# A two-layer hybrid transformer block: first modulation sums on TensorE, and a new order of work in the mixer

### What is the reference?

```python
cond = jax.nn.silu(c)
h = x
for l in range(DEPTH):
    mod = (cond @ ada_w[l] + ada_b[l]).reshape(bsz, N_MOD, 1, dm)
    sh1, sc1, g1, sh2, sc2, g2, sh3, sc3, g3 = [mod[:, i] for i in range(N_MOD)]
    u = rms_norm(h, norm_g[l, 0]) * (1.0 + sc1) + sh1
    h = h + 0.5 * g1 * swiglu(u, ffn_w_in[l, 0], ffn_w_out[l, 0])
    u = rms_norm(h, norm_g[l, 1]) * (1.0 + sc2) + sh2
    h = h + g2 * hybrid_mixer(u, ...)   # A: banded, 4 heads; B: latent, 4 heads; C: compressed + selected + window, 8 heads
    u = rms_norm(h, norm_g[l, 2]) * (1.0 + sc3) + sh3
    h = h + 0.5 * g3 * swiglu(u, ffn_w_in[l, 1], ffn_w_out[l, 1])
```

### Which lines change?

Opening: `cond` is spread over 32 columns, and TensorE multiplies each piece as it lands (four matmuls of 32 columns each, one for each 32 partitions of one PSUM bank, accumulated over the eight pieces); ScalarE copies the bank out, TensorE transposes it once, and VectorE reads the sums from PSUM. The layer's small weights and the first gate rows are loaded in block 2 of the first FFN instead of ahead of its weights. Mixer: `lat` and `kvgf` are turned ahead of `zk` and `zv`; projection A follows the latent products instead of preceding them; `qb` and `kb` are normed and turned ahead of `qa` and `ka`; the key norms, the compressed scores and the compressed probabilities move later by up to a step. In every attention step ScalarE copies the even head's turned probabilities of unit n-1 ahead of the exponents of unit n.

```diff
 # order of the aux banks
-AUX = [("zk", "dve"), ("zv", "dve"), ("lat", "dve"), ("kvgf", "act"), ("ms0", "dve"), ("ms1", "dve"),
-       ("ms2", "dve"), ("ms3", "dve"), ("uq0", "act"), ("uq1", "act"),
-       ("ukv0", "act"), ("ukv1", "act"), ("gate", "dve"), ("hid", "act"), ("qa", "act"), ("ka", "act"),
-       ("hidt", "act"), ("w2", "act"), ("qb0", "act"), ("qb1", "act"), ("kb0", "act"), ("kb1", "act"), ("kc", "act"),
+AUX = [("lat", "dve"), ("kvgf", "act"), ("zk", "dve"), ("zv", "dve"), ("ms0", "dve"), ("ms1", "dve"),
+       ("ms2", "dve"), ("ms3", "dve"), ("uq0", "act"), ("uq1", "act"), ("ukv0", "act"), ("ukv1", "act"),
+       ("gate", "dve"), ("hid", "act"), ("qb0", "act"), ("qb1", "act"), ("kb0", "act"), ("kb1", "act"),
+       ("hidt", "act"), ("w2", "act"), ("qa", "act"), ("ka", "act"), ("kc", "act"),
        ("cq0", "act"), ...
-        PREP = ["lat", "qa", "qb", "kb", "kc", "cq", "cr", "ck", "cmp"]
+        PREP = ["lat", "qb", "kb", "qa", "kc", "cq", "cr", "ck", "cmp"]
...
 # SyncE
-                    if b == 2 and l and f == 0:
-                        sp.wait_ge(h_ready, norm_at(l - 1, 2, 3))
+                    if b == 2 and f == 0:
+                        if l:
+                            sp.wait_ge(h_ready, norm_at(l - 1, 2, 3))
                         gate_bias(l, 0, 2 * DM)
                         gate_bias(l, 1, 5 * DM)
+                        small_weights(l)
...
-            gate_bias(0, 0, 2 * DM)
-            gate_bias(0, 1, 5 * DM)
...
 # TensorE, opening
-            turn_rows(0, 0)
-            keep_warm(30)
-            pe.wait_ge(acc_ready, 1)
-            for r in range(4):
-                turn_sums(acc, r * 512, r)
+            for k in range(KD):
+                ...
+                for j in range(4):
+                    i = mm(ps[32 * j:32 * j + 32, 2, :], condr[:, k, :], first[k][:, j * 512:(j + 1) * 512],
+                           start=(k == 0), stop=(k == KD - 1), skip_group_check=True)
+                i.then_inc(wide_first if k in (2, 3) else tall_first if k in (4, 5) else ada_used, 1)
+                if k == 3:
+                    turn_rows(0, 0)
+                elif k >= 4:
+                    keep_warm(4)
+            mm(ps[:, 1, :], zb[:, 0:P], zb[:, :], start=True, stop=True).then_inc(acc_sum, 1)
+            keep_warm(6)
+            turn_sums(arow, 0, 3, 1)
 # TensorE, mixer
-                for a, name in enumerate(("zk", "zv")):
-                    turn(l, name, ...)
                 pe.wait_ge(prep, prep_at(l, "lat"))
                 turn(l, "lat", ...)
                 turn(l, "kvgf", ...)
+                for a, name in enumerate(("zk", "zv")):
+                    turn(l, name, ...)
                 pe.wait_ge(accm_ready, l + 1)
                 for r in range(4):
                     turn(l, f"ms{r}", ...)
-                project(l, F_A, 512, 0)
                 ...                       # uq0, uq1, ukv0, ukv1, gate
+                project(l, F_A, 512, 0)
                 ...                       # hid
-                pe.wait_ge(prep, prep_at(l, "qa"))
-                pairs("qa", qa, (0, 1))
-                doubled("ka", kad, 0)
+                for nm, src in (("qb", qb), ("kb", kb)):
+                    pe.wait_ge(prep, prep_at(l, nm))
+                    for g in range(2):
+                        turn(l, f"{nm}{g}", ...)
                 ...                       # hidt, w2
                 project(l, F_CQ, 512, 2)
-                for nm, src in (("qb", qb), ("kb", kb)):
-                    ...
+                pe.wait_ge(prep, prep_at(l, "qa"))
+                pairs("qa", qa, (0, 1))
+                doubled("ka", kad, 0)
...
-                    if n == 3:
+                    if n == 4:
                         pe.wait_ge(prep, prep_at(l, "cmp"))
                         turn(l, "cmpt", ...)
 # ScalarE, attention
                     if n == 2:
                         out_of(l, "cr0", crT[:, 0:2, :])
                         out_of(l, "cr1", crT[:, 2:4, :])
-                        act.wait_ge(cmp_shift, l + 1)
-                        A(csc, csc, ACT.Exp, scale=SC64).then_inc(cmp_exp, 1)
                     for i in range(2):
+                        if i == 0:
+                            turned_probs(n - 1, 0)
                         if n < NU:
                             exponents(n, i)
                         if n == 2 and i == 1:
                             out_of(l, "ks", ckT[:, 0:2, :])
                             out_of(l, "kw", ckT[:, 2:4, :])
-                        if n == 3 and i == 0:
+                            act.wait_ge(cmp_shift, l + 1)
+                            A(csc, csc, ACT.Exp, scale=SC64).then_inc(cmp_exp, 1)
+                        if n == 4 and i == 0:
                             out_of(l, "cmpt", cmpT[:, :, :])
-                        turned_probs(n - 1, i)
+                        if i:
+                            turned_probs(n - 1, i)
 # VectorE, opening: the eight passes, four reductions are gone
-            for k in range(3):
-                first_piece(k)
             scale_rows(0, 0)
-            for k in range(3, KD):
-                first_piece(k)
-            ...
-                sum_parts(r, r).then_inc(mod_red, 1)
-            unit(msum[:, :], 0, 0).then_inc(mod_ready, 1)
+            dve.wait_ge(mod_ps, 4)
+            unit(ps[:, 3, :].rearrange("p (c j r) -> p j c r", c=4, j=4)[:, :, :, 0], 0, 0).then_inc(mod_ready, 1)
 # VectorE, compressed probabilities
-                    link(V.memset(cp, 0.0))
...
-                    link(tt(csc, csc, spread(cst[:, C_VIS:C_VIS + 30]), ALU.mult))
+                    link(tt(over(2), over(2), seen.broadcast_to([P, NT, C_H]), ALU.mult))
+                    V.memset(cp[:, :, :, NCMP:16], 0.0)
 # VectorE, attention
                     if n == 1:
-                        key_ropes(ck)
+                        ck = key_norms()
                     if n == 2:
+                        compressed_scores()
+                    if n == 3:
                         compressed_probs()
...
-                    if n == 0:
-                        ck = key_norms()
                     if n == 1:
-                        compressed_scores()
+                        key_ropes(ck)
```

More of the change, by code:

```diff
@@ L180, in hybrid_kernel @@
         zc = acc[:, 5056:6016].rearrange("p (a m h b) -> p a m h b", a=2, h=2, m=CL // 2)
+        condr = acc[:, 0:KD * 32].rearrange("p (k r) -> p k r", k=KD)
+        arow = acc[:, 512:1024]
         qa = at("qa", [P, NT, A_H, HD], A_MIX + 0)
@@ L260, in hybrid_kernel @@
                              "pv_ready", "o_ready"))
-        s_out = sem("out")
+        s_out, acc_sum = sem("out"), sem("acc_sum")
         chain_s = sem("chain")
@@ L470, in _, with small_weights @@
                     fill_ada(k if k < 2 else k - 4, ADAW, src)
-            gate_bias(0, 0, 2 * DM)
-            gate_bias(0, 1, 5 * DM)
-            def layer(l):
+            def small_weights(l):
                 bc = lambda ap: ap.partition_broadcast(P)
@@ L487, in layer @@
                 sp.dma_start(gw[:, :], c_gate_w[l]).then_inc(s_small, 16)
+            def layer(l):
                 ffn(l, 0)
@@ L640, in down, with turn_sums @@
                          b == 0, b == NB - 1, down_done if parts[-1] == (1, 1) else None, parts)
-            def turn_sums(src, col, bank):
+            def turn_sums(src, col, bank, first=None):
+                if first is not None:
+                    pe.wait_ge(acc_ready, first)
                 for v in range(4):
                     i = tr(ps[:, bank, v * P:(v + 1) * P], src[:, col + v * P:col + (v + 1) * P], ident)
-                i.then_inc(mod_ps, 1)
+                i.then_inc(mod_ps, 1 if first is None else 4)
             def gate_row(col, bank):
@@ L790, in mixer @@
                 pe.wait_ge(pcopy, l * 10 + 4)
-                for a, name in enumerate(("zk", "zv")):
-                    turn(l, name, [(hh * SEQ + t * P, pz[:, t, 2 * a + hh, :, :].rearrange("p d n -> p (d n)"))
-                                   for hh in range(2) for t in range(NT)])
                 pe.wait_ge(prep, prep_at(l, "lat"))
@@ L797, in mixer @@
                      + [(SEQ + t * P, pgf[:, t, :]) for t in range(NT)])
+                for a, name in enumerate(("zk", "zv")):
+                    turn(l, name, [(hh * SEQ + t * P, pz[:, t, 2 * a + hh, :, :].rearrange("p d n -> p (d n)"))
+                                   for hh in range(2) for t in range(NT)])
                 pe.wait_ge(accm_ready, l + 1)
@@ L836, in doubled @@
                                    for b in range(2) for t in range(NT)])
-                pe.wait_ge(prep, prep_at(l, "qa"))
-                pairs("qa", qa, (0, 1))
-                doubled("ka", kad, 0)
+                for nm, src in (("qb", qb), ("kb", kb)):
+                    pe.wait_ge(prep, prep_at(l, nm))
+                    for g in range(2):
```

(76 more changed lines are left out.)

### What did one profiled run look like?

How to read it: one execution, slowest core, us unless ns; L and a number is a source line. 1 busy time by engine, 2 the same in 40 slices (tenths; PEclk the granted TensorE clock), 3 DMA queues, 4 the chain that set the end, 5 groups by cost and what they waited for, 6 DMA issues and landing times.

```text
span 1187.4 us, 13470 instructions
## 1 busy us (share of the span) xinstructions
PE 1098.2 (92%) x5112; PEld 834.1 (70%) x5117; DVE 851.0 (72%) x1545; ACT 461.9 (39%) x795; POOL 25.8 (2%) x30
## 2 busy tenths in 40 slices
PE   2899999988979899999989999999888898999998
PEld 1678887755456588888767888776545666888877
DVE  6877876685988877766477778667678877756544
ACT  2443443211257553443244434322113673534431
POOL 6100000000000000000000000000000000000000
PEclk9999999999989999999999999999999999999999
DMA  9899897655622149887356998964664120976732
GB/s 366 270 385 336 298 339 249 208 167 118 212 72 71 37 173 354 286 291 254 107 180 250 388 327 310 327 218 147 153 213 141 37 71 10 319 234 201 236 117 71
DMA packets 153460, 253.70 MB, mean 214 GB/s; under 512 B 9638, under 2 KB 128052, under 8 KB 145204
## 3 DMA queue, kind: packets, MB, share of 16 engines
q1 hardware_dynamic: 152692, 251.53, 61.7%
q10 hardware_dynamic: 704, 1.30, 0.3%
HBM read 251.76 MB, written 1.05 MB: 213 GB/s over the span
## 4 chain that ended last, share of the span: by engine, by line
PE 73%; DVE 17%; DMA 5%; ACT 2%; issue 2%; SPq 1%; DVEq 0%; ACTq 0%
PE ps L601 11%; PE ps L599 11%; PE ps L600 11%; PE ps L704 7%; PE ps L620 6%; PE ps L624 6%; PE ps L622 6%; PE ps L582 4%; DMA ada<-in_ada_w_dram 4%; PE ps L611 2%; DVE wlo L1371 2%; PE ps L725 1%; PE ps L736 1%; DVE h L1394 1%; DVE sq L1393 1%
## 5 line engine op out<-in xcount | busy, mean ns | idle before, releaser
L599 PE MATMUL ps<-wh,uh 128*128 128x512 f32 x640 | 252.5, 395 | 0.0
L601 PE MATMUL ps<-wlo,uh 128*128 128x512 f32 x640 | 249.5, 390 | 0.0
L600 PE MATMUL ps<-wh,ul 128*128 128x512 f32 x640 | 249.2, 389 | 0.0
L1371 DVE TENSOR_TENSOR wlo<-wide,wh 128x1024 fp32r<-128x1024 f32 x176 | 207.5, 1218 | 11.5 <-ACT wh L991 9.8
L991 ACT CAST wh<-wide 128x1024 fp32r<-128x1024 f32 x176 | 176.0, 1050 | 9.7 <-DMA wide<-in_ffn_w_in_dram 9.7
L1465 DVE TENSOR_TENSOR fa<-fs,ps 128x512 f32<-128x512 f32 x44 | 30.3, 688 | 204.3 <-ACT fs L1021 203.9
L1021 ACT ACTIVATE fs<-ps 128x512 f32<-128x512 f32 x44 | 26.3, 597 | 339.5 <-PE ps L601 325.3
L620 PE MATMUL ps<-th,fh 128*128 128x512 f32 x352 | 140.0, 398 | 0.0
L601 PEld LDWEIGHTS ps<-wlo,uh 128*128 128x128 f32 x640 | 120.1, 188 | 25.5
L624 PE MATMUL ps<-tlo,fh 128*128 128x512 f32 x352 | 137.3, 390 | 0.0
L600 PEld LDWEIGHTS ps<-wh,ul 128*128 128x128 f32 x640 | 120.3, 188 | 24.1
(11 more groups left out here) (280 smaller groups left out, 1243.9 us busy)
## 6 DMA issues: line engine op xcount, KB each, us to landing
wide<-in_ffn_w_in_dram SPq DMA_DIRECT2D x176, 512.0 KB, 5.2
ada<-in_ada_w_dram SPq DMA_DIRECT2D x60, 1024.0 KB, 7.9
tall<-in_ffn_w_out_dram SPq DMA_DIRECT2D x44, 1024.0 KB, 6.4
wide<-in_w_in_dram SPq DMA_DIRECT2D x14, 1024.0 KB, 7.8
tall<-in_w_out_dram SPq DMA_DIRECT2D x8, 1024.0 KB, 7.4
ada<-in_ada_w_dram SPq DMA_DIRECT2D x16, 512.0 KB, 6.0
wide<-in_c_cmp_w_dram SPq DMA_DIRECT2D x4, 1024.0 KB, 10.0
wide<-in_w_in_dram SPq DMA_DIRECT2D x4, 832.0 KB, 8.5
```

The lines of the kernel that those rows point to most:

```text
L599: mm(o, uh[:, k, rows_], wh[:, hsl, :, k, :], start=(k == 0), stop=False, skip_group_check=True)
L600: mm(o, ul[:, k, rows_], wh[:, hsl, :, k, :], start=False, stop=False, skip_group_check=True)
L601: i = mm(o, uh[:, k, rows_], wlo[:, s, :, k, :], start=False, stop=(k == KD - 1), skip_group_check=True)
L1371: tt(wlo[:, n % 2, :, ks, :], raw, wh[:, (n + 1) % 2, :, ks, :].bitcast(F32), ALU.subtract)\
```

### What were the times without the change?

| what | before |
|---|---|
| median of 3 runs | 1193.82 us (1192.42 to 1196.28) |
| the profiled execution, its own time | 1189.21 us |
| its span in the trace | 1187.4 us |
| PE / PEld / DVE / ACT / POOL busy | 92 / 70 / 72 / 39 / 2 % |
| chain that ended last | PE 73%, DVE 17%, DMA 5%, ACT 2%, issue 2% |
| HBM read | 251.76 MB, mean 213 GB/s |
| first 1/40 of the span (29.7 us): PE, DMA busy, moved | under 3/10, 9/10, 366 GB/s |
| first matmul of the first FFN | at 39.78 us |
| mixer of layer 0, of layer 1 (first residual end to last) | about 236 to 411 us, about 813 to 989 us |

### What happened to the run time?

Run time stayed within half a per cent, down by 0.37%.

| | before | after |
|---|---|---|
| median of 16 runs each | 1194.11 us (1191.73 to 1196.36) | 1190.45 us (1184.44 to 1195.76) |
| ratio to before | | 0.9963, 95% interval 0.9951 to 0.9975 |
| the profiled execution, its own time | 1189.21 us | 1189.69 us |
| its span in the trace | 1187.4 us | 1187.9 us |
| mean granted clock: profiled execution | 0.980 | 0.980 |

The change saves 3.7 us, 0.37%, where 17 us were forecast. The two profiled executions have the same length, because the one of before is a lucky one: its granted clock is 0.980, where before's runs average 0.975. So the two traces are compared stage by stage, and totals come from the medians.

The account below looks back on a forecast made before the run. FFNs were taken as bound by TensorE, with gains only where it waits, in opening and mixers behind VectorE. 1193.8 - 7 (opening) - 10 (mixers) = about 1177 us, 8 in 10 between 1167 and 1187.

Parts of the forecast that it names:

- The opening: Before the first FFN: four matmuls of a piece run side by side, about 1 us, hidden under the DMA; gain 6 us.
- 1 us more gained in the first blocks: First blocks of the first FFN, whose weights no longer queue behind the small loads: perhaps 1 us on top of 6.
- Ahead of attention: Mixer before attention: norming `qb`, `kb` and `qa` under other work removes most of 3.5 us TensorE idle; first stretch gives little.
- In the first attention steps: Third mixer stretch, VectorE busy 31.54 of 35.00 us: later compressed work and two passes cut free 2 to 3 us.
- the unlikely other side: Piece matmuls run serially, 3.5 us each, and new waits in attention steps 3 and 4: about 1199 us; slower given 0.05.
- The copy of turned probabilities ahead of the exponents: Attention steps: delays the exponents by some 0.5 us in steps that TensorE fills anyway, so worth nothing.
- The sum of the mixers: Both layers' mixers: 5 us a layer taken from 15.6 us of TensorE idle behind VectorE's chains, 10 us in all.

### Why was the prediction wrong?

The change made the kernel 3.7 us faster (ratio 0.9963, interval 0.9951 to 0.9975); 17 us were forecast, 7 from the opening and 10 from the mixers. **The main cause of the small outcome is a new wait of TensorE in attention step 4.** The change turns the compressed probabilities one step later, where ScalarE copies them out only behind the first exponents of unit 4, and where the output projection cannot start without that copy: TensorE stands for 2.20 us a layer. With that copy alone moved to the head of ScalarE's step 4 the kernel took 1181.8 us, ratio 0.9899 (0.9874 to 0.9924), 7.6 us less than the change as it is and inside the range that was forecast. A second, smaller part of the shortfall is the opening, which brought 3.8 us where 7 were forecast.

- *The opening: four matmuls of a piece side by side, 1 us a piece under the DMA, `u` at 31.5 to 33 us, 6 to 7 us gained.* The mechanism was right. A piece takes 1.07 us (up to 1.93 us for the early ones), `u` begins at 33.28 us, and the first FFN starts 5.4 us earlier. The Trainium skill, TensorE: Matmul & The Clock Gate, Part 3: Packing small matmuls — row/col tiling, says that matmuls addressed to different tiles of the array run concurrently; by that, the trace agrees: 1.07 us for four against 3.5 us one after another. The size was too large: with the opening alone the kernel became 3.8 us faster (0.9968, 0.9946 to 0.9989; at most 6.4 us). The forecast had 1 us more gained in the first blocks; instead TensorE waits 0.4 to 1.1 us longer in block 1 of three of the four FFNs, where VectorE waits for a piece of `ada_w`, 2.3 us in all.
- *Ahead of attention: most of 3.5 us of idle time goes.* Half failed. The 2.5 us wait for `qa` went, but TensorE met CQ's weights before they had landed (1.0 and 2.1 us, new), and turning `lat` ahead of `zk` and `zv` took 1.2 us of waits out of one layer and none out of the other. Idle time up to CQ was 8.8 and 7.6 us in the two layers, and became 6.2 and 7.6: 2.6 us in one layer, nothing in the other. This part of the change was not run alone; the other runs leave some 1 to 3 us for it by difference, uncertain by as much again.
- *In the first attention steps: late compressed work and two cheaper passes free 2 to 3 us a layer.* This is the step that failed most. VectorE was busy 31.54 of 35.00 us, and I read that as the bound of the stretch. But what held TensorE up was the order in which VectorE and ScalarE did their work: which copy stood behind which wait, and who had still to read a PSUM bank. With the key norms, compressed scores and probabilities in their old steps, the old clearing and masking, and the rest of the change in place, the kernel took 1184.9 us (0.9924, 0.9900 to 0.9948): the later steps cost 4.7 us instead of saving 4 to 6. Idle time from the end of projection CK to unit 5 stayed at 7 us while its owners changed: gone are waits of 3.1 and 2.5 us for ScalarE's copies, new are 3.4 us for VectorE in step 2 and the 2.2 us in step 4. With only the key norms and their rotation early again the kernel took 1187.1 us (0.9939, 0.9916 to 0.9962), too near to the change to be told from it. I had named new waits in attention steps 3 and 4, but only as part of the unlikely other side.
- *The copy of turned probabilities ahead of the exponents: nothing.* Wrong. With the copy behind the exponents again the kernel took 1193.0 us (0.9995, 0.9975 to 1.0015), so it brings 3.8 us, uncertain by some 3. How it does so is only in part known. No wait came back with the old order (idle time from the end of CK to unit 5 was 7.1 and 7.2 us, as with the new one), but the mean granted clock over all runs was 0.976 instead of 0.980. Why the clock falls more often there stays open.
- *The sum of the mixers, 10 us.* With the mixer's part alone, the opening as before, the kernel took 1190.9 us (0.9984, 0.9968 to 1.0000): 2 us. TensorE's idle time over the whole trace was 89.6 us, where it was 89.2: the waits moved, and in sum none went.
- *What the forecast had no term for: the granted clock.* TensorE's clock falls from 2.4 to 1.2 GHz (1.0 to 0.5 in the trace) for some microseconds at a time, several times in each mixer; a kernel that takes waits out of the first attention steps can get some of these stretches back as well. With the copy at the head of step 4 the two pieces of work had 6.9 and 10.0 us of half clock instead of 10.3 and 13.9. The Trainium skill says in TensorE: Matmul & The Clock Gate, What's actually happening, that the low clock is the default and activity lifts it; by that, the trace agrees there (fewer waits, less time at half clock). But the kernel with the old copy order, with as much idle time, had 17.2 us of half clock in each piece in its one trace, taken from its longest run: idle time alone does not tell it.

### What carries over to other kernels?

Read what *ends* each wait, not which engine is busiest: an engine that works in order hands over late whatever stands behind its own wait, so a copy that another engine needs goes ahead of work that still waits for input. When work is moved to a later step, list what that step starts for the first time (here the output projection, in the same PSUM banks) and who now waits for the moved piece. And count idle time over a whole piece of work between two fixed events: over fixed windows 4.7 us seemed to be gained here, and over the piece nothing was.

### What did the runs show that was not expected?

The kernel before ran from 1188.2 to 1197.9 us in 31 runs, at a mean clock of 0.975, and the changed one from 1184.4 to 1195.8 us at 0.980; the fastest run of the changed kernel had 0.984 and the slowest 0.976. A single profiled execution can therefore hide, or feign, a change of 4 us: the traces of before and after differ by +0.5 us and the medians by -3.7 us. And removing a wait of 2.20 us a layer, twice in the kernel, brought 7.6 us, uncertain by some 3, where 4.4 would be its plain sum. The two pieces of work around it, 7.3 us shorter in the trace, show where more came from: 4.7 us of idle time and 2.6 us in which TensorE did the same work at a higher clock.
